# Delta-rule heads: the second products of the levels and the outputs of the two directions alternate on TensorE

**Trace summary.** The page is one execution under the profiler, slowest core; times in us unless marked ns, Lnnn a source line. Parts: engine busy times, 40 slices in busy tenths (PEclk is TensorE's granted clock), DMA queues, the critical chain, the costliest instruction groups (busy, mean ns, idle before and its releaser), DMA issues.

```text
span 2801.5 us, 53058 instructions
## 1 busy us (share of the span) xinstructions
PE 2728.7 (97%) x22084; PEld 2390.5 (85%) x22084; DVE 1435.1 (51%) x2761; ACT 1184.4 (42%) x2115; POOL 1471.0 (53%) x809
## 2 busy tenths in 40 slices
PE   7999999999999999999999999999999999999999
PEld 5888888778888888889888897899997898898999
DVE  3777326656664666405666125443184766712560
ACT  3222235334553322223222246544455565555553
POOL 2444444443324444444444442498884576596887
PEclk9999999999999999999999999999999999999999
DMA  7555323320001555434555327266563343354465
GB/s 270 193 205 196 120 85 92 96 72 4 4 4 53 188 173 173 143 98 145 179 176 170 105 93 139 85 199 187 174 191 115 114 151 121 103 177 143 150 191 165
DMA packets 105974, 380.98 MB, mean 136 GB/s; under 512 B 11367, under 2 KB 16648, under 8 KB 104456
## 3 DMA queue, kind: packets, MB, share of 16 engines
q1 hardware_dynamic: 87304, 310.47, 35.6%
q10 hardware_dynamic: 18432, 67.12, 6.8%
HBM read 373.34 MB, written 4.19 MB: 135 GB/s over the span
## 4 chain that ended last, share of the span: by engine, by line
PE 90%; POOL 3%; ACT 3%; DVE 2%; issue 1%; DMA 1%; SPq 0%; ACTq 0%; DVEq 0%
PE bank L233 25%; PE bank L235 24%; PE bank L234 24%; POOL weights_lo L226 2%; PE bank L1075 2%; DMA ada_first<-w_ada 1%; PE upper_banks L233 1%; PE upper_banks L235 1%; PE upper_banks L234 1%; PE upper_banks L1882 1%; PE upper_banks L1865 1%; PE bank L1856 1%; PE upper_banks L1052 1%; PE upper_banks L1202 1%; PE bank L1189 1%
## 5 line engine op out<-in xcount | busy, mean ns | idle before, releaser
L226 POOL TENSOR_TENSOR weights_lo<-weights_landing,weights_hi 128x1024 fp32r<-128x1024 f32 x554 | 1337.1, 2418 | 1149.0 <-ACT weights_hi L216 1147.6
L216 ACT ACTIVATE weights_hi<-weights_landing 128x1024 fp32r<-128x1024 f32 x554 | 587.2, 1061 | 1158.3 <-PE bank L235 1040.4
L233 PE MATMUL bank<-normed_hi,weights_lo 128*128 128x256 f32 (+1 forms) x2776 | 924.8, 333 | 3.0 <-DVE normed_lo L736 1.7
L234 PE MATMUL bank<-normed_lo,weights_hi 128*128 128x256 f32 (+1 forms) x2776 | 917.7, 331 | 0.0
L235 PE MATMUL bank<-normed_hi,weights_hi 128*128 128x256 f32 (+1 forms) x2776 | 917.5, 331 | 0.0
L233 PEld LDWEIGHTS bank<-normed_hi,weights_lo 128*128 128x128 f32 x2776 | 522.4, 188 | 69.3 <-issue 4.4
L235 PEld LDWEIGHTS bank<-normed_hi,weights_hi 128*128 128x128 f32 x2776 | 522.3, 188 | 56.3
L234 PEld LDWEIGHTS bank<-normed_lo,weights_hi 128*128 128x128 f32 x2776 | 522.5, 188 | 55.8
L233 PE MATMUL bank<-hidden_hi,weights_lo 128*128 128x256 f32 (+1 forms) x1026 | 340.4, 332 | 0.0
L234 PE MATMUL bank<-hidden_lo,weights_hi 128*128 128x256 f32 (+1 forms) x1026 | 339.9, 331 | 0.0
L235 PE MATMUL bank<-hidden_hi,weights_hi 128*128 128x256 f32 (+1 forms) x1026 | 339.8, 331 | 0.0
(11 more groups left out here) (473 smaller groups left out, 3685.4 us busy)
## 6 DMA issues: line engine op xcount, KB each, us to landing
weights_landing<-w_up SPq DMA_DIRECT2D x176, 512.0 KB, 3.5
ada_rows<-w_ada_rows ACTq DMA_DIRECT2D x128, 512.0 KB, 4.4
weights_landing<-w_down SPq DMA_DIRECT2D x88, 512.0 KB, 3.5
weights_landing<-w_dn SPq DMA_DIRECT2D x33, 512.0 KB, 3.5
weights_landing<-w_mlp_up SPq DMA_DIRECT2D x32, 512.0 KB, 4.1
weights_landing<-w_mlp_down SPq DMA_DIRECT2D x32, 512.0 KB, 3.7
weights_landing<-w_gate SPq DMA_DIRECT2D x24, 512.0 KB, 4.1
weights_landing<-w_xbc SPq DMA_DIRECT2D x24, 512.0 KB, 3.5
```

The costliest lines, as they stand in the source:

```text
L216: k.nc.scalar.activation(k.WH[:, u % SLOTS, :], k.W[:, u % LANDS, :], ACT.Copy).then_inc(*k.AC.mark(("unit hi", u)))
L226: k.nc.gpsimd.tensor_tensor(k.WL[:, u % SLOTS, :], k.W[:, u % LANDS, :], k.WH[:, u % SLOTS, :].bitcast(F32), ALU.subtract).then_inc(*k.PO. ...
L233: nc.tensor.matmul(out, ll, rh, start=start, stop=False, skip_group_check=True)
L234: nc.tensor.matmul(out, lh, rl, start=False, stop=False, skip_group_check=True)
```

**Starting point.**

| of the kernel before | |
|---|---|
| median of 3 runs | 2808.9 us |
| profiled execution | 2803.45 us |
| its span in the trace | 2801.5 us |
| TensorE matmul busy | 2728.7 us (97%) |
| VectorE busy | 1435.1 us (51%) |
| ScalarE busy | 1184.4 us (42%) |
| GpSimd busy | 1471.0 us (53%) |
| TensorE's share of the chain that ended last | 90% |

**Task.**

```python
decay = jnp.exp(jnp.where(causal, gc[..., :, None] - gc[..., None, :], -jnp.inf))
kb = k * beta[..., None]
lower = jnp.where(strict, jnp.einsum('nhcid,nhcjd->nhcij', kb, k) * decay, 0.0)
rhs = jnp.concatenate([v * beta[..., None], kb * jnp.exp(gc)[..., None]], axis=-1)
uw = lax.linalg.triangular_solve(lower, rhs, left_side=True, lower=True, unit_diagonal=True)
u, w = uw[..., :dv], uw[..., dv:]
qk = jnp.einsum('nhcid,nhcjd->nhcij', q, k) * decay
...
def step(state, inp):
    u_c, w_c, qk_c, qg_c, kd_c, a_c = inp
    v_new = u_c - jnp.einsum('nhik,nhkv->nhiv', w_c, state)
    o = jnp.einsum('nhik,nhkv->nhiv', qg_c, state) + jnp.einsum('nhij,nhjv->nhiv', qk_c, v_new)
    state = state * a_c[..., None, None] + jnp.einsum('nhjk,nhjv->nhkv', kd_c, v_new)
    return state, o
```

**Change tried.** In the loop over the levels on TensorE, the output products of direction d are issued right after the second level products of direction d, instead of after those of both directions. At level 6 the transposes for the next head, and at levels 1 and 6 everything else, stay where they were, since no outputs are issued there.

```diff
@@ heads_pe, in the loop over the levels s
             if t is not None:
                 for d in range(2):
                     head_vn_pe(k, pe, i - 1, t, d)
-            for d in range(2 if levels else 0):
-                head_dy_pe(k, pe, i, s, d)
+            for d in range(2):
+                if levels:
+                    head_dy_pe(k, pe, i, s, d)
+                if t is not None:
+                    head_o_pe(k, pe, i - 1, t, d)
             if after and s == LAST:
                 head_kv_pe(k, pe, i + 1)
             if s == 1 and i >= 2:
                 head_stat_pe(k, pe, i - 2)
-            if t is not None:
-                for d in range(2):
-                    head_o_pe(k, pe, i - 1, t, d)
             if after and s == 1:
                 head_decay_pe(k, pe, i + 1)
```

**Estimate beforehand.** TensorE was taken to bound the kernel, only just staying fed in the delta-rule heads. Lost cover of about 0.8 us a head over seven heads made 5.6 us more, giving 2814.5 us, range 2807 to 2820.

**Effect.** The edit hardly moved the run time (+0.36%).

The kernel after takes 2817.4 us (median of 6 runs, 2815.25 to 2823.64), the kernel before, in 6 runs, 2809.1 us. The ratio is 1.0036 with a 95% interval of 1.0025 to 1.0048: slower, by 8 to 10 us.

What follows compares the result with a forecast made beforehand.

Steps and rivals of the forecast that it cites:

- The change removes and adds no instruction: Whole change: the same instructions, with direction 0's state and output products moved between the two directions' second level products.
- The lost cover for VectorE: Delta-rule heads: direction 1's second products land 0.68 us later, delaying VectorE's sums and transposes; about 0.8 us a head.
- the products of new values wait: Level 4 states wait for products, so VectorE's 0.6 us shift comes back there: perhaps 0.4 us more.
- the second half of the key products waits: Level 3: the differences end near 744.4, so these products, due near 744.27, wait 0.2 to 0.3 us.
- the first products of level 3 wait: Chain of direction 1's second products, sum, transpose, next p: a wait of 0.1 to 0.2 us at levels 2 and 4.
- That waits add up to time: Seven heads: about 0.8 us each, 5.6 us, all on the path, as TensorE is full afterwards.
- Little waiting ahead of output 0: Before direction 0's output products: their new values and scaled copy seem just ready, so little waiting; no size given.
- The way to a faster kernel: Output 0 fills TensorE's hidden wait ahead of direction 1's second products: 0.5 us a head, 2805 us; over 0.2% faster 0.08.

**Why the prediction was right in direction and range, and short in size.**

The kernel got slower by 8 to 10 us (2809.1 to 2817.4 us, ratio 1.0036), forecast was 5.6 us more and a range of 2807 to 2820 us. Below, the stage of the heads is the stretch that holds every place of the change; in the profiled executions it grew from 206.1 to 216.5 us, by 10.4 us.

- **"The change removes and adds no instruction" was taken as: it costs TensorE nothing.** This is the term that the forecast lacked, and the main cause of the outcome: TensorE loses time at each change between 128 x 128 and 32 x 32 products. Its loads of 128 x 128 start 0.11 us apart; where 32 x 32 products follow them the distance is 0.31 us, and no releaser is shown. The alternation makes 28 more changes there and back. At level 4 the same work took 1.82 instead of 1.55 us when one more such change was put in, 0.27 us, which is 7.6 us for 28. One 128 x 128 product, put in 21 places between the second products of the two directions instead of ahead of both, cost 6.4 us of the stage (213.9 against 207.5 us) and 7.2 us of the median, with the cover for VectorE nearly untouched and no more idle time in the view of waits; 28 / 21 of the 6.4 are 8.5 us. And of the 10.4 us of the stage, 7.6 us are not in the idle times that this view lists. The Trainium skill, page "TensorEngine Tiling (Array Packing)", section "Key Properties", says that changing the tiling mode drains TensorE; it gives no time for it. The trace agrees that the change costs time, 0.20 us more from 128 x 128 to 32 x 32; that a drain is the reason, no run here shows.
- **The lost cover for VectorE was there as described, and its waits were larger than forecast.** Forecast were 0.8 us a head, the low end of its terms. In the trace the waits for states, differences, transposes and scaled copies grew by 9.7 us, 1.4 us a head. The terms that the forecast had came out well: at level 5, behind the states of level 4, the products of new values wait 3.3 us in seven heads, 0.47 each (forecast 0.4); the second half of the key products waits 0.3 us (forecast 0.2 to 0.3); the first products of level 3 wait 0.19 us for their transpose (forecast 0.1 to 0.2), while the like wait behind level 4 does not show. Missing were waits of 2.9 us at level 3: there, too, the products of new values wait for states, which stand behind the differences in VectorE's order. They are only in part the work of the alternation, since 21 products more without it brought 2.0 us of them.
- **That waits add up to time was wrong.** While TensorE waited more, its pauses without a releaser in the same stage shrank by 6.5 us (among the 32 x 32 products from 9.6 to 4.4 us), so idle time grew by only 2.8 us. Such giving back shows without the alternation too: 21 products more, 4.7 us of work by the 0.22 us of each, lengthened the stage by 1.4 us. It was luck, in part, that the forecast came near the measured time: it lacked both the cost of the changes and the shrinking of the pauses, and these two have opposite signs.
- **Little waiting ahead of output 0** held: 0.7 us over all heads for its scaled copies.
- **The way to a faster kernel**, 0.5 us a head by filling a hidden wait ahead of the second products of direction 1, is not seen: in the kernel before, the 64 loads of both directions at level 3 run through in 0.64 us.

That the changes of size cost time is shown. How the loss divides between them and the waits is not: the changes cost 7.6 to 8.5 us, the waits grew by 9.7 us, and nothing shows which of the two the shrinking pauses paid for. With VectorE's sums and transposes in the order that fits the alternation the stage fell from 216.5 to 214.3 us; the same order without the alternation made it 1.5 us longer. With the states moved ahead too the waits for them went and others, for ScalarE's copies, came in their place, and the stage stayed at 214.7 us. In neither case did the time come back to that of the kernel before, 2818.6 and 2821.2 us. The alternation alone, between kernels with the same VectorE order, cost 10.4, 6.7 and 4.7 us of stage, of which 7.6, 7.8 and 6.4 us are outside the listed idle time.

In the profiled executions another 4.2 us of the difference (14.6 us of span) lie outside the stage, where both kernels have the same code. Over the eight profiles that rest runs from 2595.4 to 2607.7 us, and the kernel before had the least; it is not put down to the change.

**What to carry to other kernels.**

Before reordering products on a busy TensorE, count the changes of tile size in the new order, not only the instructions: here one more change to 128 x 128 and back to 32 x 32 costs 0.27 to 0.30 us, and the view of waits does not list it, since the idle part of it (0.12 us) is shorter than its limit of 0.15 us; read the distance between the starts of loads. Keep products of one size together where nothing speaks against it. Before adding up waits, look for pauses that nobody releases in the same stretch, since they can shrink as the waits grow. And check, before moving a late wait by a new order on one engine, what the next engine has standing behind it in its own order; here the wait just moved from the states to ScalarE's copies.

**What the runs showed of the hardware that was not expected.**

- From 128 x 128 to 32 x 32 products the loads stand 0.31 us apart, against 0.11 us within 128 x 128 (0.20 us more). From 32 x 32 to 128 x 128 it is 0.15 us where nothing was waited for (the 0.38 us of a group of 32 loads, of which 0.23 us are its own).
- The loads of 32 x 32 products start about 0.01 us apart, but TensorE's stream has pauses of up to 1.4 us that no engine releases. They take less time where TensorE is slowed elsewhere: 10.9 us in the stage of the kernel before, 4.4 us with the alternation, 7.5 us with 21 products more.
- These pauses are bound to places in the stream of instructions and not to the 32 x 32 products. If TensorE's loads are numbered from the start of the program, all 83 pauses (over 0.15 us, ahead of a load that waits for no semaphore) in the stages of the eight traces fall on 19 places whose distances are whole multiples of 126 loads, within one: 4007, 4636, 5392, 5643, 6147 and so on. In the kernel before these places mostly lie among 32 x 32 products; with 21 products more some of them lie between the 128 x 128 products of the outputs, and the pauses went with them (0.8 us at L1202). This is what a supply of instructions in blocks would look like; that this is the reason is an inference, and no run here tests it.
